# Expert passes with twelve weight buffers, an earlier token, a later gate, and one-pass slot values

**Profile.** How to read it: one execution, slowest core, us unless ns; L and a number is a source line. 1 busy time by engine, 2 the same in 40 slices (tenths; PEclk the granted TensorE clock), 3 DMA queues, 4 the chain that set the end, 5 groups by cost and what they waited for, 6 DMA issues and landing times.

```text
span 2239.1 us, 28815 instructions
## 1 busy us (share of the span) xinstructions
PE 2209.1 (99%) x10226; PEld 1818.8 (81%) x10226; DVE 1565.5 (70%) x1732; ACT 1240.5 (55%) x1524; POOL 375.8 (17%) x179
## 2 busy tenths in 40 slices
PE   9999999999999999999999999999999999999997
PEld 7887888888888888888888887888878888888875
DVE  5557677666565566555564557586679999999998
ACT  5445454454444444444445445454457788877885
POOL 2121212222222222222221121112210000000000
PEclk9999999999999999999999999999999999999999
DMA  8454554555555555555555454455599999999996
GB/s 307 156 195 151 170 201 152 194 183 187 194 183 186 206 188 190 184 205 185 192 188 170 151 201 151 169 191 181 188 328 360 367 369 366 363 380 364 364 361 228
DMA packets 258159, 517.64 MB, mean 231 GB/s; under 512 B 9444, under 2 KB 13684, under 8 KB 256628
## 3 DMA queue, kind: packets, MB, share of 16 engines
q1 hardware_dynamic: 254624, 504.61, 64.7%
q0 software_dynamic: 3312, 11.90, 1.8%
q10 hardware_dynamic: 144, 0.05, 0.0%
HBM read 510.91 MB, written 13.65 MB: 234 GB/s over the span
## 4 chain that ended last, share of the span: by engine, by line
PE 81%; DVE 8%; issue 4%; ACT 3%; DMA 3%; DVEq 0%; ACTq 0%; POOL 0%; SPq 0%; POOLq 0%
PE acc L1610 21%; PE acc L1612 21%; PE acc L1611 21%; PE acc L1889 4%; PE acc L1891 4%; PE acc L1890 4%; DVE w_lo L1019 3%; DMA scr<-tokens_dram,slot_token 2%; ACT w_hi L665 2%; PE X L1870 1%; PE X L1714 1%; PE X L1729 1%; DVE nat L1171 1%; PE X L1638 0%; DVE eg L1514 0%
## 5 line engine op out<-in xcount | busy, mean ns | idle before, releaser
L665 ACT ACTIVATE w_hi<-raw 128x1024 fp32r<-128x1024 f32 x744 | 779.1, 1059 | 616.8 <-PE acc L1612 565.7
L1019 DVE TENSOR_TENSOR w_lo<-raw,w_hi 128x1024 fp32r<-128x1024 f32 x606 | 772.0, 1293 | 468.3 <-ACT w_hi L665 465.9
L1610 PE MATMUL acc<-w_hi,a_hi 128*128 128x512 f32 x1632 | 643.5, 394 | 3.0 <-DVE w_lo L1019 2.9
L1612 PE MATMUL acc<-w_hi,a_lo 128*128 128x512 f32 x1632 | 636.3, 390 | 0.0
L1611 PE MATMUL acc<-w_lo,a_hi 128*128 128x512 f32 x1632 | 635.6, 389 | 0.0
L594 POOL TENSOR_TENSOR w_lo<-raw,w_hi 128x1024 fp32r<-128x1024 f32 x138 | 342.9, 2485 | 1276.9 <-ACT w_hi L665 1024.8
L1610 PEld LDWEIGHTS acc<-w_hi,a_hi 128*128 128x128 f32 x1632 | 306.7, 188 | 66.9 <-issue 3.6
L1612 PEld LDWEIGHTS acc<-w_hi,a_lo 128*128 128x128 f32 x1632 | 306.4, 188 | 65.0
L1611 PEld LDWEIGHTS acc<-w_lo,a_hi 128*128 128x128 f32 x1632 | 306.8, 188 | 61.8
L1889 PE MATMUL acc<-w_hi,a_hi 128*128 128x512 f32 x752 | 301.7, 401 | 4.1 <-DVE w_lo L1019 4.0
L1891 PE MATMUL acc<-w_hi,a_lo 128*128 128x512 f32 x752 | 293.7, 391 | 0.0
(11 more groups left out here) (227 smaller groups left out, 1451.0 us busy)
## 6 DMA issues: line engine op xcount, KB each, us to landing
raw<-in_w_in SPq DMA_DIRECT2D x111, 1024.0 KB, 4.9
raw<-in_moe_w_gate SPq DMA_DIRECT2D x64, 1024.0 KB, 12.9
more_raw<-in_moe_w_up SPq DMA_DIRECT2D x64, 1024.0 KB, 13.0
raw<-in_dense_w_gate SPq DMA_DIRECT2D x44, 1024.0 KB, 5.0
raw<-in_dense_w_up SPq DMA_DIRECT2D x44, 1024.0 KB, 5.0
raw<-in_dense_w_down SPq DMA_DIRECT2D x44, 1024.0 KB, 5.1
raw<-in_w_out SPq DMA_DIRECT2D x32, 1024.0 KB, 5.2
raw<-in_moe_w_down SPq DMA_DIRECT2D x32, 1024.0 KB, 12.1
```

The source lines that it names most:

```text
L665: nc.scalar.activation(w_hi[:, slot], raw_tile(tile)[1][:, u % TILE_UNITS], ACT.Copy)\
L1019: nc.vector.tensor_tensor(w_lo[:, slot], raw_tile(u // TILE_UNITS)[1][:, u % TILE_UNITS], w_hi[:, slot].bitcast(F32), ALU.subtract).then_i ...
L1610: nc.tensor.matmul(dst, hi, w_hi[:, slot, c], start=first and c == 0, stop=False)
L1612: ins = nc.tensor.matmul(dst, lo, w_hi[:, slot, c], start=False, stop=last and c == UNIT_CHUNKS - 1)
```

**Old kernel.**

- Median of three runs: 2241.28 us
- Profiled execution, its own time: 2240.86 us
- Its span: 2239.1 us
- TensorE (PE) busy: 2209.1 us (99%)
- VectorE (DVE) busy: 1565.5 us (70%)
- ScalarE (ACT) busy: 1240.5 us (55%)
- GpSimd (POOL) busy: 375.8 us (17%)
- DMA moved: 517.64 MB, mean 231 GB/s

**Computes.**

```python
def moe_swiglu(h, router_w, wg, wu, wd):
    tokens = h.reshape(b * s, d)
    probs = jax.nn.softmax((tokens @ router_w).astype(jnp.float32), axis=-1)
    top_p, top_i = lax.top_k(probs, TOP_K)
    top_p = top_p / jnp.sum(top_p, axis=-1, keepdims=True)
    gates = jnp.sum(jax.nn.one_hot(top_i, N_EXPERTS, dtype=jnp.float32) * top_p[..., None], axis=1)
    y = jnp.zeros_like(tokens)
    for e in range(N_EXPERTS):
        y = y + gates[:, e:e + 1] * swiglu(tokens, wg[e], wu[e], wd[e])
    return y.reshape(b, s, d)
```

**Modification.** Expert tiles go round twelve buffers. The first expert tile goes to `scr`; the others are four `raw` slots, four of `more_raw`, the space of the masks, that of the turned queries and keys, and the two halves of `h`. The final gain, which lies in the turned queries and keys, and the return of `h` are loaded late in the last pass. The slot products run at unit 24 of 48 instead of 30, with `pick` and the values in fp32r, the values split in high and low columns that one reduction adds up. The token is read at unit 25, the gate at 32 as before. In the stick-breaking attention the second pair's last two steps come a unit later.

```diff
-MOE_SLOTS = 8
+MORE_SLOTS = 4
+MOE_SLOTS = 12
-    SB_STEPS = {..., "values": (5, 17), "turn": (9, 21)}
+    SB_STEPS = {..., "values": (5, 18), "turn": (9, 22)}
-    slots_at, slots_read = DOWN0 - 2, DOWN0
+    slots_at, token_read, slots_read = DOWN0 - 8, DOWN0 - 7, DOWN0
...
+        first_home = as_tile(scr[:])
+        moe_homes = [(RAW_SLOTS, as_tile(masks_raw[:, 0:TILE_UNITS * UNIT_CHUNKS * COLS]))]
+        moe_homes += [(s, raw[:, s]) for s in range(RAW_SLOTS)]
+        moe_homes += [(RAW_SLOTS + 1 + b, as_tile(h[:, b])) for b in range(BLOCKS)]
+        moe_homes += [(RAW_SLOTS + 3 + s, more_raw[:, s]) for s in range(MORE_SLOTS)]
+        moe_homes += [(RAW_SLOTS + 3 + MORE_SLOTS, as_tile(qk_raw[:]))]
+        H_TILES, MORE_TILES = (6, 8), (8, 12)
...
+                    if ahead == 0:
+                        sp_.wait_ge(oT_ready, 8 * DEPTH)
+                    elif ahead == 1:
+                        sp_.wait_ge(m_ready, 4 * DEPTH)
+                    elif ahead < H_TILES[0]:
+                        low_ready(sp_, TILE_UNITS * (tile - RAW_SLOTS - 2) + TILE_UNITS - 1)
+                    elif ahead < H_TILES[1]:
+                        sp_.wait_ge(h_out, 16 * NCOL)
...
+                    else:
+                        sp_.wait_ge(used, M0)
...
+                    load(tile + 4, up[0])
+                    load(tile + 5, up[1])
+                    load(tile + 8, next_gate[0])
+                    load(tile + 9, next_gate[1])
+                    load(tile + 6, up[2])
+                    load(tile + 7, up[3])
+                    load(tile + 10, next_gate[2])
+                    load(tile + 11, next_gate[3])
...
+                    finish_pass(e, passes - 1)
+                    low_ready(sp_, M0 + TILE_UNITS * MOE_SLOTS + TILE_UNITS - 1, PASS_UNITS, passes - 1)
+                    for half, t in enumerate(fin):
+                        sp_.dma_start(t, final_norm...).then_inc(fin_in, 16)
+                    low_ready(sp_, M0 + TILE_UNITS * (MOE_SLOTS + H_TILES[1] - 1) + TILE_UNITS - 1, PASS_UNITS, passes - 1)
                     sp_.wait_ge(rows_out, lin(16 * (NCOL - 1), 16, passes))
                     for c in range(NCOL):
                         sp_.dma_start(h[:, :, c * COLS:(c + 1) * COLS],
...
+            low_ready(pool, M0 + TILE_UNITS - 1)
             nc.gpsimd.memset(x_rows[:], 0.0).then_inc(pool_own, 1)
...
-                pool.wait_ge(slot_ready, lin(n + 1, per, i))
+                pool.wait_ge(token_ready, lin(n + 1, per, i))
...
+            nc.vector.tensor_copy(tv_split[:, :, :, 0], tv[:]).then_inc(dve_own, 1)
+            dve.wait_ge(dve_own, own.up())
+            nc.vector.tensor_tensor(tv_split[:, :, :, 1], tv[:], tv_split[:, :, :, 0].bitcast(F32), ALU.subtract)\
+              .then_inc(gates_ready, 1)
...
+            def read_token(n, per=0, i=None):
                 dve.wait_ge(slots_ps, lin(n + 1, per, i))
                 if i is not None:
                     dve.wait_ge(gathered, lin(16 * n, 16 * per, i))
+                nc.vector.reduce_sum(slot_values_[:], X[:, 1, 0:6].rearrange("p (t v) -> p v t", t=2), AX.X).then_inc(dve_own, 1)
+                dve.wait_ge(dve_own, own.up())
+                nc.vector.tensor_scalar(slot_token[:], slot_values_[:, 0:1], float(NO_TOKEN), None, ALU.add).then_inc(token_ready, 1)
+            def read_slots(i=None):
+                if i is not None:
                     dve.wait_ge(free[1], lin(ffn_uses[1] + HALVES, 4, i))
-                nc.vector.tensor_copy(rt[:, 94:96], X[:, 1, 1:3])
-                nc.vector.tensor_scalar(slot_token[:], X[:, 1, 0:1], float(NO_TOKEN), None, ALU.add).then_inc(slot_ready, 1)
+                nc.vector.tensor_copy(rt[:, 94:96], slot_values_[:, 1:3]).then_inc(slot_ready, 1)
...
-                        ins = nc.tensor.matmul(X[:, 1, 0:3], pick[:, b, j], tv[:, b, j], start=b + j == 0, stop=b + j == 2)
+                        ins = nc.tensor.matmul(X[:, 1, 0:6], pick[:, b, j], tv_split[:, b, j].rearrange("p t v -> p (t v)"), start=b + j == 0, stop=b + j == 2)
```

More of the change, by code:

```diff
@@ L104, in trunk @@
     quad_start = [(1 + max(j for j in range(NJ) if jobs[j][0] == q)) * JOB_UNITS for q in range(4)]
-    SB_STEPS = {"scores": (1, 13), "sums": (2, 14), "weights": (4, 16), "turned": (5, 17), "values": (5, 17), "turn": (9, 21)}
+    SB_STEPS = {"scores": (1, 13), "sums": (2, 14), "weights": (4, 16), "turned": (5, 17), "values": (5, 18), "turn": (9, 22)}
     FOX_STEPS = {"scores": (2, 11), "second": (5, 14), "values": (6, 17), "turn": (9, 20)}
@@ L138, in trunk @@
     TABLE = 16
-    OWN_DVE_PASS = 5
+    OWN_DVE_PASS = 6
     SEAM = UP_UNITS + 2
@@ L142, in trunk @@
     NO_TOKEN = 4096
-    assert MAX_PASSES < TABLE and M0 % 8 == 0 and PASS_TILES % MOE_SLOTS == 0
+    assert MAX_PASSES < TABLE and M0 % 8 == 0 and PASS_TILES == 2 * MOE_SLOTS
     groups_before = [0, GROUPS[0]]
@@ L180, in trunk @@
             o_hi, o_lo = (attention.enter_context(nc.sbuf_tensor(name, [P, CH, BLOCKS * P], F32R)) for name in ("o_hi", "o_lo"))
-        more_raw = sb("more_raw", [P, MOE_SLOTS - RAW_SLOTS, TILE_UNITS, UNIT_CHUNKS, COLS])
+        more_raw = sb("more_raw", [P, MORE_SLOTS, TILE_UNITS, UNIT_CHUNKS, COLS])
         scr = sb("scr", [P, 4 * COLS])
@@ L186, in trunk @@
         sp = sb("sp", [P, 2, PW])
-        wT = sb("wT", [P, 2, PW])
+        with ExitStack() as weights:
+            wT = weights.enter_context(nc.sbuf_tensor("wT", [P, 2, PW], F32))
+        pick_ = sb("pick", [P, 2, 2, P], F32R)
+        pick_any_ = sb("pick_any", [P, 2, P])
+        pick, pick_any = pick_[:], pick_any_[:]
         nat = sb("nat", [P, 4, BLOCKS, COLS])
@@ L193, in trunk @@
         eg = sb("eg", [P, BLOCKS, COLS])
-        qT = sb("qT", [P, QUAD, BLOCKS * P])
-        kT = sb("kT", [P, QUAD, BLOCKS * P])
+        with ExitStack() as turned:
+            qT, kT = (turned.enter_context(nc.sbuf_tensor(name, [P, QUAD, BLOCKS * P], F32)) for name in ("qT", "kT"))
+        qk_raw = sb("qk_raw", [P, 2 * QUAD * BLOCKS * P])
         ob = sb("ob", [P, 4, P])
@@ L199, in trunk @@
         tri_le = sb("tri_le", [P, P])
-        sb_neg = sb("sb_neg", [P, PW])
-        fx_neg = sb("fx_neg", [P, PW])
-        fx_bias = sb("fx_bias", [P, QUAD, PW])
+        with ExitStack() as masks:
+            sb_neg = masks.enter_context(nc.sbuf_tensor("sb_neg", [P, PW], F32))
+            fx_neg = masks.enter_context(nc.sbuf_tensor("fx_neg", [P, PW], F32))
+            fx_bias = masks.enter_context(nc.sbuf_tensor("fx_bias", [P, QUAD, PW], F32))
+        masks_raw = sb("masks_raw", [P, (QUAD + 2) * PW])
         thin_hi = sb("thin_hi", [P, 3, CH, HEADS], F32R)
@@ L230, in trunk @@
         count = sp[:].rearrange("p a n -> p (a n)")[:, 0:P]
-        pick = wT[:].rearrange("p a n -> p (a n)")[:, 0:4 * P].rearrange("p (b j n) -> p b j n", b=2, j=2)
-        pick_any = wT[:].rearrange("p a n -> p (a n)")[:, 4 * P:6 * P].rearrange("p (b n) -> p b n", b=2)
         gate_all = nat[:, 2]
@@ L240, in trunk @@
         tv = sb("tv", [P, 2, 2, 3])
+        tv_split = sb("tv_split", [P, 2, 2, 2, 3], F32R)
+        slot_values_ = sb("slot_values", [P, 3])
         in_order = sb("in_order", [P, 3, 8])
@@ L254, in trunk, with as_tile @@
         x_rows = scr
+        def as_tile(t):
+            return t.rearrange("p (u c n) -> p u c n", u=TILE_UNITS, c=UNIT_CHUNKS)
+        first_home = as_tile(scr[:])
[5 more added lines that the diff above has]
+        H_TILES, MORE_TILES = (6, 8), (8, 12)
+        assert len(moe_homes) == MOE_SLOTS
         h_gained = raw[:, 0:2].rearrange("p s u c n -> p (s u c n)").rearrange("p (b n) -> p b n", b=BLOCKS)
@@ L270, in trunk @@
         loaded = [sem(f"loaded{s}") for s in range(MOE_SLOTS)]
+        first_home_in = sem("first_home_in")
         hi_ready = sem("hi_ready")
@@ L365, in trunk @@
         slot_ready = sem("slot_ready")
+        token_ready = sem("token_ready")
         hT_ps = sem("hT_ps")
@@ L386, in raw_tile @@
         def raw_tile(tile):
-            s = tile % RAW_SLOTS if tile < M0 // TILE_UNITS else (tile - M0 // TILE_UNITS) % MOE_SLOTS
-            return s, raw[:, s] if s < RAW_SLOTS else more_raw[:, s - RAW_SLOTS]
+            ahead = tile - M0 // TILE_UNITS
+            if ahead < 0:
+                return tile % RAW_SLOTS, raw[:, tile % RAW_SLOTS]
+            if ahead == 0:
+                return None, first_home
+            return moe_homes[(ahead - 1) % MOE_SLOTS]
         def tile_loaded(eng, tile, per=0, i=None):
             s, _ = raw_tile(tile)
-            if tile < M0 // TILE_UNITS:
+            ahead = tile - M0 // TILE_UNITS
+            if ahead == 0:
+                eng.wait_ge(first_home_in, 16)
+            elif ahead < 0:
                 eng.wait_ge(loaded[s], lin(16 * (tile // RAW_SLOTS + 1), 16 * per // (TILE_UNITS * RAW_SLOTS), i))
             else:
-                turn = (tile - M0 // TILE_UNITS) // MOE_SLOTS + 1
+                turn = (ahead - 1) // MOE_SLOTS + 1
```

(72 more changed lines are left out.)

**Predicted.** TensorE, busy 98.97 and 98.92 of 100 us, was taken to set the expert passes' pace; savings of 3.8, 2.2 and 1 us make 7 us, less perhaps 1 us given back: 2235 us, range 2230 to 2242.

**Outcome.** Run time went down by 0.65%.

The changed kernel takes 2226.78 us (median of four runs, 2226.61 to 2227.18) beside 2241.20 us for the kernel before: a ratio of 0.9935, with a 95% interval of 0.9922 to 0.9947. The forecast was 2235 us; the gain is 14.4 us, not 6.

The account below looks back on a forecast made before the run.

Parts of the forecast that it names:

- The shift by one unit in the stick-breaking steps should not matter: In the attention, the second pair's last two steps one unit later: claimed not to matter, no gain counted.
- Only TensorE's work and idle time in the passes can be saved, 7 us less 1 us given back: In the expert passes of about 70.6 us, TensorE sets the pace: 7 us saved, perhaps 1 us given back.
- The waits for low parts: First products of expert passes wait 3.5 us for low parts behind VectorE's activation; 1 us counted as saved.
- Extra VectorE steps and later copies may give back 1 us: In the experts, extra VectorE steps and a later start of the copies to DRAM may cost 1 us.
- The gather's wait: Before the transposes of gathered token rows: token known seven units sooner, so their 2.2 us of idle time goes.
- The one-pass slot values: Slot-value products in the expert passes: half of 6.6 us plus half of the first set, 0.47 us, saves 3.8 us.
- The four more buffers by themselves save little: Expert weight loads: little saved alone, no product waits for weights; they let full DMA engines keep up with shorter passes.
- The slower way: At the end, late residual rows make add-backs wait about 12 us, giving about 2247 us; slower had chance 0.10.

**Why the prediction was wrong.**

The kernel became 14.4 us faster, and 6 us were forecast. The main cause of the miss: about half of the gain comes from the attention, where the change moves the values product of the second stick-breaking pair from unit 17 to unit 18, and the turn after it from 21 to 22. That move alone, in the kernel before, takes 2241.2 us to 2234.33 us; put back alone in the changed kernel, it costs 7.3 us (2234.07 us). The other half comes from the expert passes, each about 1 us shorter, and needs both the earlier token (6.9 us slower without it) and the four more buffers (6.8 us slower without them).

- **"The shift by one unit in the stick-breaking steps should not matter": the step that failed.** TensorE waited 2.35 us in each layer for ScalarE's copy of the turned weights, which stood behind a norm and a weight rounding in ScalarE's stream. In the second layer the granted clock then had a mean of 0.57 over 4 us. By marks in the traces of before and after, the places cost 2.6 and 4.2 us. The wait, 4.7 us in two, heads TensorE's list of waits before the change; every row that the prediction rests on comes from the experts' part of the trace.

- **Only TensorE's work and idle time in the passes can be saved, 7 us less 1 us given back: the sum came out by luck, its terms did not.** The passes gain 6.95 us by the trace, and the way to them, with the router and the first gather, gives back 0.43 us. By the starts of TensorE's instructions over seven passes, 9.7 us are saved and 3.0 us given back.

- **The waits for low parts, of whose 3.5 us 1 us was counted: mis-sized.** In the passes after the change none is left, and the distances from one weight product to the next shrink by 3.8 us in seven passes. That more buffers do not shorten these waits was right: with everything of the change but the buffers they are gone too in the first four passes, while with the attention move alone 2.7 us of them stay in the passes. By the traces it is another part of the change that ends them, which the prediction does not mention: the silu product, VectorE's step that ends the activation, comes a unit later, so that VectorE makes a low part ahead of it. That was not tried alone.

- **Extra VectorE steps and later copies may give back 1 us: mis-sized.** The transposes of the hidden values now wait longer for VectorE's product of these values (their weight loads 8.3 us over the whole span, where it was 3.0): from the weight product before them to their start it is 6.8 us in all over seven passes, where it was 3.8.

- **The gather's wait, put at 2.2 us from the idle time before the transposes: mis-sized.** Reading the token numbers of the next pass as late as before, with all else changed, costs 6.9 us (2233.64 us). There a late pass has 11.09 us instead of 10.07 from the transposes of its second hidden half to those of the gathered rows. The row of idle time shows 0.44 us of these 1.02 us, for two reasons. It counts from the modelled end of the last product; by the starts 0.59 us stand there. The other 0.43 us lie among the weight products in front, where VectorE's small steps on the token put off the low part of the hidden values (it starts 2.73 us after the transposes in place of 2.20). In the kernel before the change, too, the starts show more than the idle time: from the weight products to the transposes of gathered rows it was 9.7 us in all over seven passes, and it is 6.5 us after, 3.2 us less. By the chain, the late token's way to the rows, a hidden product, a low part, the token and a gather of 8.41 us, takes longer than TensorE's own work in that stretch.

- **The one-pass slot values, put at 3.8 us with those ahead of the first pass: near by the trace, and not tried alone.** Their busy time fell from 6.6 to 3.5 us as said, and from their start to the next weight product a pass now takes 0.37 us in place of 0.81. But the part of a pass that holds them, from the transposes of the first hidden half to those of the second, shortened only from 23.25 to 22.99 us, by 0.26 us: the new wait at its end took the rest back.

- **"The four more buffers by themselves save little": right for a single pass, and wrong about what they are worth.** With everything but the buffers the kernel takes 2233.55 us, 6.8 us more than with them. Its passes are 69.56 us for four in a row, then 71.47 to 71.76 us; in the longest ScalarE waits 2.1 and 1.7 us for weights. So the transfers need about 71.7 us for a pass of weights, TensorE 69.57 us, and some 2.1 us are drawn from the stock of loaded tiles in every pass. Leaving a twelfth of the weight bytes of each pass unloaded, and nothing else, gave 2226.78 us with eight buffers: the rate of the transfers is the limit, and the buffers are the stock that bridges it to the end. Four more tiles are worth 4/24 of 71.7 us, about 12 us of transfers (an estimate). The prediction's sentence that they "let the full DMA engines keep up" had the mechanism; it gave it no price. Its reason for a small one, that no product was seen to wait for weights, holds only for passes of 70.6 us, and there the loading queue's wait for free buffers had already shrunk from 52.8 to 6.1 us in 70 us.

- **The slower way, residual rows that return too late at the end: did not come.** From the last hidden transposes to the end it is 39.20 us, beside 39.23 before the change.

The Trainium skill ("DMA: Bandwidth & Descriptors", section "Issuing engines are not separate DMA queues") says that transfers run on the same 16 DMA engines whichever engine starts them. Here the gather and the add-back of rows, started by GpSimd, took 5.0% of the 16 engines' time beside 97.2% for the weights in a late pass with eight buffers, which agrees.

**What to carry to other kernels.**

Read the list of TensorE's waits over the whole span for every line that a diff moves, small ones too: one unit of room between a copy and its reader was worth as much here as all the work on the experts. Where a stream of weights and TensorE are nearly matched, look at the loading queue's waits for free buffers pass by pass, and not at their sum: a shrinking wait warns that the stock of loaded tiles is being drawn down, and a shorter pass draws on it faster. Whether it runs out before the end is told by the waits for weights, pass by pass. Then two parts of a change can be worth little without each other, and each must be tried without the other before its price is told. And measure a stall from start to start, as idle time counted from a modelled end shows only a part of it.

**What was not expected of the hardware.**

- Two equal waits of 2.35 us, in the same step of two layers, had different prices: 2.6 us with the granted clock at 1.00, and 4.2 us with a mean of 0.57 over the next 4 us. In the kernel before it was the second layer that paid more; with the move put back in the changed kernel it was the first, with 0.57 there and 1.00 in the second.
- The busy share of the DMA engines did not tell here whether transfers limit a pass. With eight buffers it was 1.02 in a pass of 69.56 us and again 1.02 in one of 71.76 us that waited for weights; with a twelfth of the weights gone it was still 0.99, with 52.3 us of waiting for free buffers in 70 us.
